# Order of the last router chunks, the first gathers and one index computation around the expert tiles of an encoder block on eight cores

**Trace summary.** How to read it: one execution, slowest core, us unless ns; L and a number is a source line. 1 busy time by engine, 2 the same in 40 slices (tenths; PEclk the granted TensorE clock), 3 DMA queues, 4 the chain that set the end, 5 groups by cost and what they waited for, 6 DMA issues and landing times.

```text
span 2553.9 us, 32299 instructions; the slowest of 8 cores (2495.1 to 2553.9 us)
## 1 busy us (share of the span) xinstructions
PE 1689.9 (66%) x10115; PEld 821.2 (32%) x10115; DVE 1387.5 (54%) x2351; ACT 992.1 (39%) x1616; POOL 525.1 (21%) x495
## 2 busy tenths in 40 slices
PE   0587767787696668958486786868653488887400
PEld 0343323343343234423132342424221244444200
DVE  2446728755646266746355463737364144444597
ACT  4254535553455134523243343434342233333221
POOL 0000000000001011211212121213021355454362
PEclk9898888998898789979798897989776699999855
DMA  9446796348688954493874738485730668779598
GB/s 222 126 139 178 164 199 164 119 141 168 118 202 144 208 131 103 118 87 107 56 146 62 120 77 132 92 137 99 111 62 25 228 230 288 242 224 327 186 283 296
DMA packets 183064, 399.92 MB, mean 157 GB/s; under 512 B 75862, under 2 KB 88283, under 8 KB 173426
## 3 DMA queue, kind: packets, MB, share of 16 engines
q1 hardware_dynamic: 132434, 225.34, 32.8%
q0 software_dynamic: 41248, 147.35, 29.8%
q10 hardware_dynamic: 9216, 25.17, 2.7%
HBM read 451.85 MB, written 166.77 MB: 242 GB/s over the span
## 4 chain that ended last, share of the span: by engine, by line
DMA 33%; PE 27%; issue 13%; DVE 12%; ACT 9%; SPq 2%; POOL 2%; DVEq 0%; ACTq 0%; POOLq 0%
DMA yv<-y_s 9%; PE PS L1247 7%; DMA wt<-wc_s,IDXW 5%; PE PS L1501 5%; PE PS L828 3%; DMA y_s<-yt 3%; PE PS L721 2%; DMA x_s<-xr 2%; PE PS L1527 2%; DMA tok_s<-c2t,idx_all 2%; DMA xin<-x 2%; DMA out<-xc 2%; DMA wo_s<-wob 2%; PE PS L879 1%; DMA convw_t<-convw 1%
## 5 line engine op out<-in xcount | busy, mean ns | idle before, releaser
L1130 PE MATMUL PS<-wz,hTc 128*128 128x512 bf16 x1536 | 386.0, 397 | 12.2 <-DVE rs L1155 5.0
L1247 PE MATMUL PS<-wout,yT 128*128 128x512 bf16 x1024 | 260.6, 419 | 21.1 <-ACT gv L1150 10.4
L1130 PEld LDWEIGHTS PS<-wz,hTc 128*128 128x128 bf16 x1536 | 153.2, 102 | 210.2 <-issue 54.5
L1501 PE MATMUL PS<-wt,hsT 128*128 128x512 bf16 x760 | 184.9, 387 | 24.0 <-DMA wt<-wc_s,IDXW 23.5
L721 PE MATMUL PS<-hT,winx 128*128 128x512 bf16 x768 | 170.1, 381 | 8.5 <-ACT pre L724 7.9
L1205 DVE TENSOR_TENSOR yv<-yv,ytm 128x1024 f32<-128x1024 f32 x31 | 37.9, 1223 | 248.0 <-DMA yv<-y_s 248.0
L1247 PEld LDWEIGHTS PS<-wout,yT 128*128 128x128 bf16 x1024 | 105.9, 105 | 171.4 <-issue 77.7
L1531 DVE TENSOR_TENSOR yst<-PS,gate_bc 128x1024 bf16<-128x1024 f32 x95 | 116.1, 1224 | 50.7 <-PE PS L1527 32.5
L879 PE MATMUL PS<-RR,gT 128*128 128x512 bf16 x256 | 106.5, 416 | 54.7 <-DVE hT L702 21.6
L828 PE MATMUL PS<-pre,dgall 128*128 128x512 bf16 x480 | 119.5, 411 | 33.4 <-DVE pre L729 23.1
L990 POOL DMA_DIRECT2D wc_s<-w13p x32 | 17.4, 544 | 584.9 <-DVE lgt L1274 157.7
(11 more groups left out here) (295 smaller groups left out, 3460.0 us busy)
## 6 DMA issues: line engine op xcount, KB each, us to landing
wc_s<-w13p POOLq DMA_DIRECT2D x32, 1024.0 KB, 13.1
ys_s<-yst SPq DMA_DIRECT2D x95, 256.0 KB
xin<-x SPq DMA_DIRECT2D x32, 512.0 KB, 7.3
xin<-w_ada SPq DMA_DIRECT2D x32, 512.0 KB, 6.7
y_s<-yt SPq DMA_DIRECT2D x32, 512.0 KB, 3.4
wc_s<-w2p POOLq DMA_DIRECT2D x32, 512.0 KB, 18.3
xr<-x SPq DMA_DIRECT2D x32, 512.0 KB, 8.4
yv<-y_s SPq DMA_DIRECT2D x32, 512.0 KB, 9.8
```

The costliest lines, as they stand in the source:

```text
L1130: e.matmul(v.ap(n, 1), lhsT=hT_[:, k, :], rhs=wz[:, k, c0:c0 + 512], start=(k == 0), stop=False)
L1247: ins = e.matmul(vo.ap(n, 1), lhsT=yt_[:, kc, :], rhs=wout3[:, kc, n * 512:(n + 1) * 512], start=(kc == 0), stop=(kc == 15))
L1501: ins = e.matmul(v.ap(), lhsT=h_[:, k, :], rhs=w_[:, k * 512:(k + 1) * 512], start=(k == 0), stop=(k == 7))
```

**Old kernel.**

| | before |
|---|---|
| time, median of 3 runs (lowest to highest) | 2574.94 us (2557.39 to 2599.62) |
| profiled execution: its time / span of the slowest core | 2555.48 us / 2553.9 us (cores 2495.1 to 2553.9) |
| PE / DVE / ACT / POOL busy | 66% / 54% / 39% / 21% |
| DMA moved, mean | 399.92 MB, 157 GB/s |
| chain that ended last | DMA 33%, PE 27%, issue 13%, DVE 12%, ACT 9% |

**Reference program.**

```python
mix = jnp.concatenate([y_a, y_b], axis=-1)                 # (S, 2048)
x = x + gate1 * (mix @ w_out)                               # out-projection
h = rmsnorm(x, norm2_g) * (1.0 + scale2) + shift2
g_idx = jnp.argmax(h @ w_rg + b_rg, axis=-1)                # 1 of 4 groups
e_sel = logits of the 8 experts of that group
top_v, top_i = lax.top_k(e_sel, 2)                          # 2 of its 8 experts
for e in range(32):                                         # SwiGLU, 1024 -> 256 -> 1024
    out += comb[:, e:e+1] * ((silu(h @ w1[e]) * (h @ w3[e])) @ w2[e])
x = x + gate2 * out ; result = rmsnorm(x, final_g)
```

**Change tried.** In the loop over chunks, the out-projection of the last chunk (31) is written behind `moein(30)` and `router(28, 3)` and no longer ahead of them. The placement counts 14 us and not 2 us for the landing of a scatter of token numbers. For the first two tiles, the gather of the token rows is written ahead of that of the weights. The first operation of the index computation for the last stage (`pf`, from which `IDXP` comes) has to wait for the last operation written for step n = 12 of the loop over tiles.

```diff
-    def dma(self, eng, fn, group, reads=(), writes=(), nbytes=65536, after=(), dur=None):
+    def dma(self, eng, fn, group, reads=(), writes=(), nbytes=65536, after=(), dur=None, land=2.0):
...
-        o.nbytes = nbytes
+        o.nbytes, o.land = nbytes, land
...
                     dma_free = max(dma_free, s + d) + o.nbytes / 270e3
-                    o.t1 = dma_free + 2.0
+                    o.t1 = dma_free + o.land
...
-                    ("hsc", q, i), reads=[(idx_all, c0, i), c2t, "tok0"], writes=[("tok", c0 + q, i)], nbytes=1 << 14)
+                    ("hsc", q, i), reads=[(idx_all, c0, i), c2t, "tok0"], writes=[("tok", c0 + q, i)], nbytes=1 << 14, land=14.0)
...
-        if 1 <= i <= NCH:
+        if 1 <= i < NCH:
             outp(i - 1)
         if i < NCH:
             mixer(i)
...
                 router(NCH - 4, 3)
             elif c == NCH - 1:
                 router(c, 1)
+        if i == NCH:
+            outp(i - 1)
...
     def t_load(i):
         t = t_no(i)
+        def rows():
+            dma("pool", lambda e: e.indirect_dma_start(out=hst[i % NH][:], ...), ("hst", i % NH), reads=[IDXT] + H2D,
+                writes=[hst[i % NH]], nbytes=1 << 18)
+        if i < 2:
+            rows()
         dma("pool", lambda e: e.indirect_dma_start(out=wt[i % NSTR][:], ...), ("wt", i % NSTR), reads=[IDXW] + WC,
             writes=[wt[i % NSTR]], nbytes=1 << 19)
-        dma("pool", lambda e: e.indirect_dma_start(out=hst[i % NH][:], ...), ("hst", i % NH), reads=[IDXT] + H2D,
-            writes=[hst[i % NH]], nbytes=1 << 18)
+        if i >= 2:
+            rows()
...
         if n == 12:
 
-            op("dve", lambda e: e.tensor_copy(out=pf[:], in_=idx_all[:].rearrange("p c k -> p (c k)")),
+            mk = [P.ops[-1]]
+            op("dve", lambda e: e.tensor_copy(out=pf[:], in_=idx_all[:].rearrange("p c k -> p (c k)")), after=mk,
```

More of the change, by code:

```diff
@@ L24 @@
     __slots__ = ("eng", "fn", "deps", "sig", "is_dma", "dsem", "dval", "grp", "dur", "lat", "tab", "vts", "idx",
-                 "npred", "succ", "ready", "t0", "t1", "xdeps", "nbytes", "known")
+                 "npred", "succ", "ready", "t0", "t1", "xdeps", "nbytes", "known", "land")
 class VT:
@@ L111, in op @@
         o.eng, o.fn, o.is_dma, o.sig, o.dsem, o.dval = eng, fn, False, None, None, 0
-        o.dur, o.lat, o.tab, o.nbytes, o.known = dur, 0.06, tab, 0, None
+        o.dur, o.lat, o.tab, o.nbytes, o.known, o.land = dur, 0.06, tab, 0, None, 2.0
         rk, wk, vts = [], [], []
@@ L1482, in t_load @@
         t = t_no(i)
+        def rows():
+            dma("pool", lambda e: e.indirect_dma_start(out=hst[i % NH][:], out_offset=None, in_=h2_d[:, :], in_offset=IOA(ap=IDXT[:, t:t + 1], axis=0),
+                                                       bounds_check=breg(e, S - 1), oob_is_err=False), ("hst", i % NH), reads=[IDXT] + H2D,
+                writes=[hst[i % NH]], nbytes=1 << 18)
+        if i < 2:
+            rows()
         dma("pool", lambda e: e.indirect_dma_start(out=wt[i % NSTR][:], out_offset=None, in_=wc_d[:, :], in_offset=IOA(ap=IDXW[:, t:t + 1], axis=0),
@@ L1485, in t_load @@
             writes=[wt[i % NSTR]], nbytes=1 << 19)
-        dma("pool", lambda e: e.indirect_dma_start(out=hst[i % NH][:], out_offset=None, in_=h2_d[:, :], in_offset=IOA(ap=IDXT[:, t:t + 1], axis=0),
-                                                   bounds_check=breg(e, S - 1), oob_is_err=False), ("hst", i % NH), reads=[IDXT] + H2D,
-            writes=[hst[i % NH]], nbytes=1 << 18)
+        if i >= 2:
+            rows()
     def t_T(i):
```

**Predicted.** Taking the kernel as bound by latency where the change acts, the prediction summed 7 us at the tiles' start plus some 3 us in first rounds, less 1 us, to 9 us (0.4%): 2560 us, range 2534 to 2588.

**After the run.** The edit cost 0.65% of the run time.

The kernel became slower by 0.65%: a ratio to the kernel before of 1.0065, with a 95% interval of 1.0044 to 1.0086. The medians of 35 runs each are 2576.97 us after and 2562.26 us before.

A forecast was written before the change was run, and what follows sets the result against it.

The forecast's parts named there:

- a gain of 7 us at the start of the tiles: Start of the tiles: token rows land at about 2000 us and not 2007, with all weights there; 7 us gained.
- 3 us in their first rounds: First rounds of the tiles: some 3 us gained.
- less 1 us: End of the second pass: writing the out-projection later costs it about 1 us.
- The weights would start 13 us earlier, in an idle stretch: Ahead of the tiles: first weight gathers go before the read-back, starting at about 1970 us, 13 us earlier.
- the first rows would be there 7 us sooner: Ahead of the tiles: token rows land at about 2000 us and not 2007, despite the read-back served behind weights.
- priced it at 300 GB/s: Read-back of the token table: behind up to five weight gathers, 7.9 MB or 26 us at an estimated 300 GB/s.
- A delayed read-back was the strongest way to a slower kernel: Ahead of the tiles: read-back starved behind weights delays every token row another 15 us; time about 2590 us.
- Six of the eight scatters would leave under the last out-projection: End of the second pass: six leave under or right after it; the last two an estimated 2 to 3 us earlier.
- the rows written ahead of the weights: First two tiles: row gathers written first change little, since the weights become ready earlier.
- The index computation adds 7 us where VectorE is half idle: Tiles: moving it there removes some 2 us of VectorE work ahead of IDXW and adds 7 us.

**Why the prediction was wrong.**

The kernel was forecast 0.4% faster and came out 0.65% slower (ratio 1.0065, interval 1.0044 to 1.0086). The sum had a gain of 7 us at the start of the tiles and 3 us in their first rounds, less 1 us. That gain did not come, and two things that the sum put at nothing cost the time. **By a fit over all variants the largest cost is the order of the second pass**, 5.5 us of the slowest core's time (standard error 2.0), which the prediction did not look at; the index computation among the tiles is the second at 3.6 us (2.3).

The 14 us for a scatter's landing went to all routers; weight-conversion jobs that wait for a scatter were moved, and with them the order of all engines from the middle of that pass on. On both chips where old and new order were profiled, the pass was longer with the new one. Two kernels that differ in this part alone took 1086.8 and 1076.1 us for it, and 2553.4 and 2546.1 us for the whole span, as means of the cores; with 1070.6 us for another kernel of the old order on that chip, and 1071.6 against 1056.5 us on the second chip (a kernel with this part alone, and one with the early weights alone), the difference is 11 to 16 us. One profile each stands behind these numbers, and two with the same order lay 5.5 us apart.

The costs are a fit over 126 runs of seven variants and the kernel before. In the span averaged over the cores, which varies less, the two are equal: 7.5 us (1.7) and 7.4 us (1.9). So each is shown to lengthen that span, by some four standard errors, and which of them is larger is not settled. With 1.1 us (2.1) for the early weights the sum for the slowest core is 10.2 us, 0.40%. That is in line with the 0.45% that the whole change measured on one of these chips (its runs are among the 126), and below the 0.65% of the larger measurement, whose interval begins at 0.44%.

Point by point:

- *The weights would start 13 us earlier, in an idle stretch, and the first rows would be there 7 us sooner.* The first half came true: the first weight gather went 4.2 us after the last scatter and not 16.1 us. **The second half is the step of the sum that failed.** The prediction did see that the read-back of the token table would be served behind the weights, and priced it at 300 GB/s from the start of the weights. But the scatters were still landing for 15.5 us after the last was issued (core 7), and in the first 20 us of that stretch 63 GB/s were moved, not 300. The read-back took 25.1 us from its issue, and the stretch from the last out-projection to the first expert matmul grew from 66.2 to 74.9 us (means of eight cores). With the weights held back until the read-back had landed it was 61.3 us.
- *A delayed read-back was the strongest way to a slower kernel, at 15 us.* The mechanism was right; the stretch grew by 8.7 us, not 15. In time it cost 1.1 us (2.1) of the slowest core. The tiles got part of it back, since the first five weights were there when they began: with the early weights alone, the first tile's activation came 9.1 us later after the pass than with the reordered pass alone on the same chip, and the fifth tile's 5.2 us later. So a gain of about 4 us in the first rounds did come, near the 3 us of the sum, and only paid for part of the later start. Where the rest was made up is not shown; the tiles as a whole took 396.2 and 393.4 us.
- *Six of the eight scatters would leave under the last out-projection.* They did not: the first left 14.6 us after the end of the last out-projection in both traces (core 7). The placement takes what can start first, and the operations of `moein(30)` and `router(28, 3)` become ready when they did before. Written later, the out-projection is where it was, on every engine; the same goes for the rows written ahead of the weights, where the prediction expected little, rightly.
- *The index computation adds 7 us where VectorE is half idle, which was put at nothing.* VectorE's mean share was the wrong number to read: each tile passes through VectorE twice on its way through TensorE. With this part alone, TensorE's expert matmuls stood 7.3 us apart where about 3 us are usual. Before, the same work lay where TensorE had nothing to do. The loss sits between the tenth and the twentieth tile, 48.3 to 49.5 us with this part and 42.0 to 43.9 us without. All tiles took 391.6 us as a mean of the four profiled kernels without it (386.1 to 396.2 us) and 400.7 us in six with it (396.8 to 404.1 us).

What is not settled: which of the moved instructions makes the second pass longer. Two conversion jobs issued within 2 us, and then a store and a load that landed 24 and 27 us after their issue, were seen on one core, but the variant whose jobs no longer wait for a scatter did not get faster (1.0104 [1.0046, 1.0161]), though the new waits of TensorE were gone and the pass was 6 us shorter.

**What to carry to other kernels.**

Where a program's order comes from a placement, a changed estimate is a change to everything that hangs on the operation, and a changed place in the text may be no change at all: compare the instruction order of every engine, before and after, over the whole program, ahead of pricing anything. A small transfer that others wait for goes into a queue ahead of the large ones, and what counts as idle there is the queue until its last small transfer has landed, not the bytes moved. (Here the wrong order moved a wait by 9 us and the time by 1.1 us, with a standard error of 2.1.) Work moved off an idle stretch onto an engine that is half busy costs what it holds up, not what is left of that engine's share.

**What the runs showed of the hardware.**

The eight scatters of 128 single numbers each move almost nothing, and yet they held their queue: on core 7 the weight gathers issued right behind them came in slowly (63 GB/s over 20 us at a DMA share of 0.66) until the last scatter had landed, 15.5 us after its issue, and then at 277 GB/s over the next 24 us. That the weights behind it make a scatter land later is not shown: over the eight cores the last one landed 8.0 to 15.5 us after its issue with them, and 6.3 to 14.0 us in the kernel before; with the read-back put ahead of the weights again it took 15.4 us on core 7. And the chips differ by more than the change does: the kernel before had a median of 2532.62 us on one chip, 2548.56 us on another and 2565.38 us on a third, and its span averaged over the cores differed likewise (2502, 2524 and 2536 us).
